# Mixing the pooled channels one branch unit later in the last stage of a hybrid trunk layer

## The chip, the cores and the metric

The kernel is one program that runs on all 8 cores of a Trainium2 chip (two dies of four cores). Each core works on 128 of the 1024 prompt positions and on one of the 8 sample sequences (8 positions), so 136 new positions in all. The cores exchange nothing. The metric is the device time in microseconds of the slowest core.

## The reference

One layer of a causal decoder trunk with three parallel branches (attention A, HGRN2 recurrence B, multi-scale pooling C), each gated, projected, merged and projected again. What matters here is branch C and the merge:

```
# C: trailing means over 2, 4, 8, 16 positions, minus the token, per group of 128 channels
pooled = concat(means) - u
mixed  = einsum('blgc,gcd->blgd', pooled by group, pool_w)     # four 128 x 128 maps
o_c    = mixed * pool_scale
y_c    = o_c * silu(cg)
gates  = sigmoid(mg)                                           # one per branch and channel
merged = gates_a * (y_a @ w_br_a) + gates_b * (y_b @ w_br_b) + gates_c * (y_c @ w_br_c)
x_next = x + rmsnorm(merged @ w_out)
```

## The kernel before

Everything is float32, channels on the 128 partitions and the 136 new positions along the free axis. The weights come as a stream of quarters of 512 KB (two blocks of 128 rows by 512 columns), in the order in which they are used. SyncE (SP) issues them all on one queue, in `load_upto` (line 344), into a ring of 18 places in the last stage: 8 of `w_raw` and 10 of `w_raw_more`. A place is loaded again once TensorE has used its quarter.

The last stage, from line 1730 on, is a list of units, `MERGE`: gate00, gate01, branch00, branch01, gate10, branch10, gate11, branch11, gate20, and so on. In the code a unit name is followed by the branch (0 is B, 1 is C, 2 is A) and by the half of the 1024 output channels. A gate unit and a branch unit of B have four quarters, a branch unit of C or A two. One quarter is 8 matmuls of 128x128 by 128x136, and the profile lists each float32 matmul as two MATMUL records, so that a quarter shows as 16 records and a unit of four quarters as 64. All of these matmuls are issued in one helper, line 386. gate00 is computed at the end of the stage before; the last stage begins on TensorE with gate01.

A unit fills four PSUM banks, taken in turn from a ring of 8 (`banks.take`, which waits until whoever read the bank last has freed it). ScalarE turns a gate unit into `m_gate` by a sigmoid (line 1791). VectorE's `gated_branch` multiplies a branch unit by its gate (line 1821) and, for C and A, adds it to the sum (line 1829).

The pooled channels are prepared on VectorE at the start of the last stage: running sums (line 1841), times the inverse counts `c_count` (line 1847), minus the token (lines 1850 and 1851). Line 1847 waits at its first pass for two transfers, `c_count` and `c_pool_w` (lines 1801 and 1802), which SP issues in the middle of the weight stream, behind the second quarter of branch01 and ahead of its third. Then VectorE raises `pooled_ready` (line 1852), on which TensorE waits for its four mixing matmuls (line 1768, eight records, two PSUM banks). VectorE scales and gates their result into the C part of `y_branches` (line 1858) and raises `yc_ready`, on which TensorE waits ahead of branch10. The tail after the merge is the output projection (line 386), the sum of squares (line 1779) and the normalisation (lines 1874 to 1884).

TensorE and VectorE execute in the written order. Before the change TensorE's order is gate01, branch00, mix, branch01, gate10, branch10; VectorE's is pooled channels, `gated_branch(0, 0)`, the scaling of the mix, `gated_branch(0, 1)` and the rest.

Of the kernel before, what the change touches and what calls it, by code (L numbers as in the profile page):

```python
# [118 lines left out]
MERGE = [("gate", 0, 0), ("gate", 0, 1), ("branch", 0, 0), ("branch", 0, 1)]  # L119
# [42 lines left out]
def build_program(ins, outs):  # L162
# [4 lines left out]
    with ctx:  # L167
# [208 lines left out]
        def light_quarter(pe, name, q, x, apart=True):  # L376


            n = quarter(name, q)
            nq = 4 if name[:3] == "out" else units[name][1]  # L380
            wait_raw(pe, n)
            for m in range(4):
                if q == 0:
                    light_banks[name, m] = banks.take(pe, (name, m), light=apart)
                for k in (2 * q, 2 * q + 1):
                    mm = pe.matmul(light_banks[name, m][:, 0:x(k).shape[-1]], raw_of(n)[:, k % 2, m * P:(m + 1) * P], x(k),  # L386
                                   start=(k == 0), stop=(k == 2 * nq - 1))
                steps.mark(mm, *([(name, m)] if q == nq - 1 else []), *([("used", n)] if m == 3 else []))
# [3 lines left out]
        def light(pe, name, x, apart=True):  # L392
            for q in range(units[name][1]):
                light_quarter(pe, name, q, x, apart)
# [437 lines left out]
        with ExitStack() as scope:  # L832
# [20 lines left out]
            GATES = (("bg0", gate_b, 0), ("bg1", gate_b, 4), ("cg", gate_c, 0), ("ag", gate_a, 0))  # L853
            ORDER = [(name, q) for name in ("bg0", "bg1", "cu", "cg") for q in range(4)]
            GATE_NO = {name: i for i, (name, _, _) in enumerate(GATES)}

            def second(x, n):
# [4 lines left out]
            with nc.Block() as block:  # L862
# [88 lines left out]
                def _(act):  # L951
                    def sigmoids(name):
                        i = GATE_NO[name]
                        if i > 1:
                            act.wait_ge(gate_done, i - 1)
                        for m in range(4):
                            bank = banks.read(act, (name, m))
                            act.activation(sig[i % 2][:, m, :], bank[:, 0:NEW], ACT.Sigmoid).then_inc(sig_ready, 1)
                        _, z, at = GATES[i]
                        for m in range(4):  # L960
                            bank = banks.read(act, (name, m))
                            ins = act.activation(z[:, at + m, :], bank[:, 0:NEW], ACT.Copy)
                            banks.free(ins, (name, m))
# [766 lines left out]
        with ExitStack() as scope:  # L1730
# [21 lines left out]
            with nc.Block() as block:  # L1752
                @block.tensor
                def _(pe):
                    for kind, b, e in MERGE[1:]:
                        if kind == "gate":
                            light(pe, f"gate{b}{e}", x_new)
                            continue
                        if (b, e) == (1, 0):
                            pe.wait_ge(yc_ready, 1)  # L1760
                        light(pe, f"branch{b}{e}", lambda k: y[:, BR[b] + k, :])
                        if (b, e) == (0, 0):
                            pe.wait_ge(pool_in, 32)
                            pe.wait_ge(pooled_ready, 1)
                            for c in range(2):
                                bank = banks.take(pe, ("mix", c))
                                for g in range(2):
                                    mm = pe.matmul(bank[:, g * NEW:(g + 1) * NEW], pw[:, 2 * c + g, :],  # L1768
                                                   pooled[:, 2 * c + g, :], start=True, stop=True)
                                steps.mark(mm, ("mix", c))  # L1770
                    for half in range(2):
                        pe.wait_ge(m_ready, 4 * half + 4)
                        for e in range(2):
                            for q in (2 * half, 2 * half + 1):
                                light_quarter(pe, f"out{e}", q, lambda k: merged[:, k, :])
                    bank = banks.take(pe, "oss")
                    for k in range(KO):
                        pe.wait_ge(o_ready, k + 1)
                        mm = pe.matmul(bank[:, 0:NEW], ones[:, :], o_sq[:, k, :], start=(k == 0), stop=(k == KO - 1))  # L1779
                    steps.mark(mm, "oss")  # L1780
# [30 lines left out]
                def _(dve):  # L1811
                    ch = Chain(dve, "dve")

                    def gated_branch(b, e):
                        i = 2 * b + e
                        u = f"branch{b}{e}"
                        dst = merged[:, 4 * e:4 * e + 4, :] if b == 0 else part[i % 2][:, :, :]
                        for m in range(4):
                            banks.freed(dve, (f"gate{b}{e}", m))
                            bank = banks.read(dve, (u, m))  # L1820
                            ins = dve.tensor_tensor(dst[:, m, :], bank[:, 0:NEW], sig[i % 2][:, m, :], ALU.mult)
                            banks.free(ins, (u, m))
                        for m in range(4):
                            banks.freed(dve, (u, m))
                            dve.sem_inc(gated, 1)
                        if b:
                            x = merged[:, 4 * e:4 * e + 4, :]
                            for m in range(4):
                                ins = dve.tensor_tensor(x[:, m, :], x[:, m, :], dst[:, m, :], ALU.add)
                                if b == 2:  # L1830
                                    ins.then_inc(m_ready, 1)
                                else:
                                    ch.step(ins)
                            ch.wait()
# [16 lines left out]
                    ch.link(dve.tensor_tensor(pooled[:, :, OWN:NEW], pooled[:, :, OWN:NEW], ext_s[:, :, POOL:], ALU.subtract))  # L1851
                    dve.sem_inc(pooled_ready, 1)
                    gated_branch(0, 0)

                    for c in range(2):
                        bank = banks.read(dve, ("mix", c))
# [7 lines left out]
                        banks.freed(dve, ("mix", c))  # L1864
                    ch.wait()
                    dve.sem_inc(yc_ready, 1)
                    for kind, b, e in MERGE[3:]:
                        if kind == "branch":
                            gated_branch(b, e)
                    for k in range(KO):  # L1870
# [93 lines left out]
```

## Time and profile before

| | |
|---|---|
| median of three runs | 664.23 us (lowest 661.60, highest 691.77) |
| the profiled execution | 665.96 us, slowest core 664.4 us from first to last instruction |
| spans of cores 0 to 7 in it | 654.4, 663.0, 660.1, 664.4, 655.6, 664.3, 661.2, 659.2 us |
| TensorE busy on the slowest core | 601.1 us, 90% of the span |
| VectorE, ScalarE, GpSimd busy | 213.6, 165.6, 83.1 us |
| transfers | 90.14 MB, mean 136 GB/s over the span |

The time is that of the slowest core, so what counts is the latest end among eight spans; between the span of the slowest core and the time of the execution lie 1.56 us. The busy shares are means over stages of different kinds; for this change only the last stage, some 95 us, is to be read, core by core.

### The profile page before, as it was taken

The page shows a single profiled execution, that of the slowest core. Times are in us where ns is not written, and L with a number is a line of the kernel's source. Part 1 is how long each engine was busy: PE and PEld are TensorE (multiplying, and loading weights), DVE is VectorE, ACT ScalarE, POOL GpSimd, SP SyncE. Part 2 cuts the span into 40 slices and gives each one's busy share as a digit, 9 for nine tenths or more (in the row PEclk, how much of TensorE's full clock was granted, in tenths as well). Part 3 has the DMA queues.
Part 4 walks back from the last instruction along what each step waited for, and adds up shares of the span by engine and source line. Part 5 has one row for each costly group of instructions (what it writes and reads, how often), then busy time and mean ns, then how long its engine had stood idle before and what let it go on. Part 6 is the DMA issues. An engine that isn't in the chain of part 4 may idle for free. (4 is left out here: it accounts for less than half of the span.)

```text
span 664.4 us, 11336 instructions; the slowest of 8 cores (654.4 to 664.4 us)
## 1 busy us (share of the span) xinstructions
PE 601.1 (90%) x4358; PEld 562.6 (85%) x4358; DVE 213.6 (32%) x378; ACT 165.6 (25%) x314; POOL 83.1 (13%) x41
## 2 busy tenths in 40 slices
PE   3974999999999999899996999999199999889994
PEld 3874999888999888799995999997189999889994
DVE  1489435100153200365361112242353132131214
ACT  3333314101213210020531101423762230101002
POOL 0003404010424000010010000060071400000000
PEclk9977999999999999899999899999779899989998
DMA  7974213000312100365299635676660043999910
GB/s 200 243 268 140 83 32 96 1 33 0 96 34 58 39 0 1 97 197 187 74 138 299 219 91 173 214 212 197 197 208 1 18 127 83 302 342 312 331 51 34
DMA packets 35668, 90.14 MB, mean 136 GB/s; under 512 B 5520, under 2 KB 16016, under 8 KB 35488
## 3 DMA queue, kind: packets, MB, share of 16 engines
q1 hardware_dynamic: 35616, 89.42, 44.9%
q8 instruction: 36, 0.59, 0.4%
q14 instruction: 16, 0.13, 0.1%
HBM read 86.07 MB, written 3.34 MB: 135 GB/s over the span
## 5 line engine op out<-in xcount | busy, mean ns | idle before, releaser
L386 PE MATMUL psum<-xf,w_raw 128*128 128x136 f32 (+1 forms) x896 | 110.6, 284 | 3.5 <-PEq L534 2.1
L386 PEld LDWEIGHTS psum<-xf,w_raw 128*128 128x128 f32 x896 | 107.7, 192 | 5.0 <-issue 4.6
L364 POOL TENSOR_TENSOR w_lo<-w_raw,w_hi 128x1024 fp32r<-128x1024 f32 x26 | 67.3, 2599 | 197.1 <-ACT w_hi L355 196.8
L435 PE MATMUL psum<-w_hi,xc 128*128 128x512 f32 x224 | 73.8, 401 | 0.0
L420 PE MATMUL psum<-xc,w_hi 128*128 128x344 f32 x336 | 62.2, 320 | 0.0
L420 PEld LDWEIGHTS psum<-xc,w_hi 128*128 128x128 f32 x336 | 54.4, 188 | 0.2
L435 PEld LDWEIGHTS psum<-w_hi,xc 128*128 128x128 f32 x224 | 42.1, 188 | 9.5
L435 PE MATMUL psum<-w_lo,xc 128*128 128x512 f32 x112 | 44.3, 395 | 0.0
L355 ACT ACTIVATE w_hi<-w_raw 128x1024 fp32r<-128x1024 f32 x32 | 32.9, 1056 | 37.4 <-PE psum L1371 15.3
L1228 PE MATMUL psum<-xc,a_q_keys 128*128 128x256 f32 (+1 forms) x192 | 39.4, 388 | 0.0
L420 PE MATMUL psum<-xc,w_lo 128*128 128x344 f32 x168 | 35.4, 318 | 0.0
L1228 PEld LDWEIGHTS psum<-xc,a_q_keys 128*128 128x128 f32 x192 | 33.9, 213 | 1.8
L386 PE MATMUL psum<-y_branches,w_raw 128*128 128x136 f32 x192 | 27.0, 304 | 8.1 <-DMA w_raw<-in_weights 8.1
L386 PEld LDWEIGHTS psum<-y_branches,w_raw 128*128 128x128 f32 x192 | 26.0, 212 | 9.5 <-issue 9.5
L453 DVE COPY b_area<-psum 8x512 f32<-8x512 f32 x2 | 1.4, 682 | 100.9 <-PE psum L445 100.9
L420 PEld LDWEIGHTS psum<-xc,w_lo 128*128 128x128 f32 x168 | 28.0, 188 | 0.0
L718 ACT ACTIVATE s_area<-psum 128x512 f32<-128x512 f32 x14 | 8.4, 601 | 76.8 <-PE psum L435 76.8
L1371 PE MATMUL psum<-a_x_u,w_hi 128*128 128x272 f32 x128 | 26.9, 309 | 0.0
L1575 DVE TENSOR_TENSOR a_q_keys<-psum,a_q_keys 128x512 fp32r<-128x512 f32 x16 | 11.1, 692 | 45.4 <-ACT a_q_keys L1421 45.4
L1343 PE MATMUL psum<-a_prob_t,a_x_rows 128*128 128x128 f32 x128 | 24.9, 276 | 0.4 <-ACT a_prob_t_sample L1464 0.4
L435 PEld LDWEIGHTS psum<-w_lo,xc 128*128 128x128 f32 x112 | 21.1, 189 | 4.4
L1345 PE MATMUL psum<-a_prob_t,a_x_rows 128*128 128x128 f32 x128 | 24.7, 275 | 0.0
(264 smaller groups left out, 935.2 us busy)
## 6 DMA issues: line engine op xcount, KB each, us to landing
w_raw<-in_weights SPq DMA_DIRECT2D x112, 512.0 KB, 6.9
w_raw_more<-in_weights SPq DMA_DIRECT2D x24, 512.0 KB, 15.6
s_area<-in_x_c SPq DMA_DIRECT2D x4, 1032.0 KB, 13.6
a_x_rows<-in_x_r SPq DMA_DIRECT2D x4, 1024.0 KB, 14.9
a_v_cached<-in_v_cached SPq DMA_DIRECT2D x1, 1280.0 KB, 8.2
a_k_cached<-in_k_cached SPq DMA_DIRECT2D x2, 512.0 KB, 10.6
a_mask<-in_mask_core SPq DMA_DIRECT2D x1, 720.0 KB, 11.4
y_branches<-in_x_o SPq DMA_DIRECT2D x1, 608.0 KB, 4.7
```

What stands on the lines that cost most here:

```text
L355: act.activation(w_hi[:, s % NQ, :, :], raw_of(n), ACT.Copy).then_inc(hi_ready, 1)
L364: eng.tensor_tensor(w_lo[:, s, :, :], raw_of(n), w_hi[:, s, :, :].bitcast(F32), ALU.subtract).then_inc(lo_ready[who], 1)
L386: mm = pe.matmul(light_banks[name, m][:, 0:x(k).shape[-1]], raw_of(n)[:, k % 2, m * P:(m + 1) * P], x(k), start=(k == 0), stop=(k == 2 * n ...
L420: mm = pe.matmul(out, w_tile(w, name, k, m), x(k)[:, part, :], start=(k == 0 and w is w_hi and part == 0 and not shared), stop=(k == KO - ...
L435: mm = pe.matmul(out, x(k)[:, part, :], w_row(w, name, k), start=(k == 0 and w is w_hi and part == 0), stop=(k == KO - 1 and part == 1))
L453: ch.link(dve.tensor_copy(dst, bank[SLO:SLO + TB, :]))
L718: banks.free(act.activation(dst, bank[:, :], ACT.Copy), ("v", blk, m))
L1228: mm = pe.matmul(out, q2[(k + KO * (2 - g)) % Q2][:, w, j * P:(j + 1) * P], xc[:, k, part, c:c + CLS * n - CLS + 1:CLS], start=(k == 0 and ...
L1343: pe.matmul(out[:, :, j, :], x_r[:, 2 * j, k * P:(k + 1) * P], pt[g][:, 0, j * P:(j + 1) * P], start=True, stop=False)
L1345: mm = pe.matmul(out[:, :, j, :], x_r[:, 2 * j + 1, k * P:(k + 1) * P], pt[g][:, 1, j * P:(j + 1) * P], start=False, stop=True)
L1371: mm = pe.matmul(own[m][:, 0:2 * NEW].rearrange("p (a n) -> p a n", a=2), w_tile(w, u, k, m), xu[:, k, part, 0:m + 2:m + 1, :], start=(k = ...
L1575: banks.free(dve.tensor_tensor(q2[i % Q2][:, 1, :].rearrange(form, j=CLS, h=AH), bank.rearrange("p (h j i) -> p h j i", h=AH, j=CLS), q2[i ...
```

## The change

The mixing matmuls move on TensorE from behind branch00 to behind branch01. On VectorE `gated_branch(0, 1)` moves ahead of the scaling of the mix. Nothing is added, removed or resized, and SP, ScalarE and GpSimd execute what they did.

```
-                        if (b, e) == (0, 0):
+                        if (b, e) == (0, 1):
                             pe.wait_ge(pool_in, 32)
                             pe.wait_ge(pooled_ready, 1)
                             for c in range(2):
...
                     dve.sem_inc(pooled_ready, 1)
                     gated_branch(0, 0)
+                    gated_branch(0, 1)
...
-                    for kind, b, e in MERGE[3:]:
+                    for kind, b, e in MERGE[4:]:
                         if kind == "branch":
                             gated_branch(b, e)
```

TensorE's order at the start of the last stage, before (the first row is gate01; then branch00, the mix, branch01, and gate10 in two rows, since its quarters lie in both rings):

```order
L386 MATMUL psum<-xf,w_raw 128x136 x32
L386 MATMUL psum<-y_branches,w_raw_more 128x136 x32
L1768 MATMUL psum<-c_pooled,c_pool_w 128x136 x4
L386 MATMUL psum<-y_branches,w_raw_more 128x136 x32
L386 MATMUL psum<-xf,w_raw_more 128x136 x16
L386 MATMUL psum<-xf,w_raw 128x136 x16
L386 MATMUL psum<-y_branches,w_raw 128x136 x16
```

The same stretch of TensorE after:

```order
L386 MATMUL psum<-xf,w_raw 128x136 x32
L386 MATMUL psum<-y_branches,w_raw_more 128x136 x64
L1768 MATMUL psum<-c_pooled,c_pool_w 128x136 x4
L386 MATMUL psum<-xf,w_raw_more 128x136 x16
L386 MATMUL psum<-xf,w_raw 128x136 x16
L386 MATMUL psum<-y_branches,w_raw 128x136 x16
```

branch00 and branch01 now stand together, 64 matmuls, ahead of the mix; between the mix and branch10, which needs its result, one unit is left (gate10) where two were.

VectorE's order around the end of the pooled channels, before (`m_merged` is the gated half of branch B, `y_branches` the scaled mix):

```order
L1850 TENSOR_TENSOR c_pooled<-c_pooled,pool_ext 128x4x128
L1851 TENSOR_TENSOR c_pooled<-c_pooled,pool_ext_sample 128x4x8
L1821 TENSOR_TENSOR m_merged<-psum,m_gate 128x136 x4
L1858 SCALAR_TENSOR_TENSOR y_branches<-psum,p_scale,gate_c 128x136 x4
L1821 TENSOR_TENSOR m_merged<-psum,m_gate 128x136 x4
L1821 TENSOR_TENSOR m_part<-psum,m_gate 128x136 x4
```

And after:

```order
L1850 TENSOR_TENSOR c_pooled<-c_pooled,pool_ext 128x4x128
L1851 TENSOR_TENSOR c_pooled<-c_pooled,pool_ext_sample 128x4x8
L1821 TENSOR_TENSOR m_merged<-psum,m_gate 128x136 x8
L1859 SCALAR_TENSOR_TENSOR y_branches<-psum,p_scale,gate_c 128x136 x4
L1821 TENSOR_TENSOR m_part<-psum,m_gate 128x136 x4
```

The four multiplies of branch01 have moved ahead of the four that scale the mix (line 1859 after is line 1858 before).

## Rows read from the trace of the kernel before

**Rows 1.** Span and mean granted clock of four of the eight cores.

```profile
core 0: 654.4 us, clock 0.958
core 1: 663.0 us, clock 0.953
...
core 3: 664.4 us, clock 0.953
...
core 5: 664.3 us, clock 0.953
```

**Rows 2.** Core 3, chain that ended last: start us, us, what.

```profile
564.65 14.60 DMA c_pool_w<-in_pool_w
...
585.99 67.68 PE psum L386 x576
```

**Rows 3.** Core 3, timeline: start us, us, engine line; in brackets idle before, releaser.

```profile
565.52 2.39 SPq L344 DMA_DIRECT2D w_raw_more<-in_weights  x4
...
572.06 7.58 PE L386 MATMUL psum<-y_branches,w_raw_more 128*128 128x136 f32 x64
572.32 0.28 ACT L1791 ACTIVATE m_gate<-psum 128x136 f32<-128x136 f32 x1 [0.18 <-PE psum L386]
579.34 0.29 DVE L1847 TENSOR_TENSOR c_pooled<-c_sum,c_count 128x128 f32<-128x128 f32 x1 [14.11 <-DMA c_pool_w<-in_pool_w]
...
583.57 0.18 DVE L1851 TENSOR_TENSOR c_pooled<-c_pooled,pool_ext_sample 128x32 f32<-128x32 f32 x1
...
584.09 0.92 DVE L1821 TENSOR_TENSOR m_merged<-psum,m_gate 128x136 f32<-128x136 f32 x4 [0.33 <-DVE c_pooled L1851]
584.12 1.87 PE L1768 MATMUL psum<-c_pooled,c_pool_w 128*128 128x136 f32 x8 [4.48 <-DVEq L1852]
...
585.78 8.59 PE L386 MATMUL psum<-y_branches,w_raw_more 128*128 128x136 f32 x64
586.17 0.63 DVE L1858 SCALAR_TENSOR_TENSOR y_branches<-psum,p_scale,gate_c 128x136 f32<-128x136 f32 x2 [0.17 <-DVE y_branches L1858]
...
594.20 3.87 PE L386 MATMUL psum<-xf,w_raw_more 128*128 128x136 f32 x32
```

**Rows 4.** Core 0, timeline of TensorE: branch00, mix, branch01, gate10.

```profile
568.49 7.58 PE L386 MATMUL psum<-y_branches,w_raw_more 128*128 128x136 f32 x64
575.90 1.09 PE L1768 MATMUL psum<-c_pooled,c_pool_w 128*128 128x136 f32 x8
576.83 7.58 PE L386 MATMUL psum<-y_branches,w_raw_more 128*128 128x136 f32 x64
584.25 3.87 PE L386 MATMUL psum<-xf,w_raw_more 128*128 128x136 f32 x32
```

**Rows 5.** Core 1, timeline of TensorE: branch00, mix, gate10.

```profile
572.40 7.58 PE L386 MATMUL psum<-y_branches,w_raw_more 128*128 128x136 f32 x64
582.71 1.16 PE L1768 MATMUL psum<-c_pooled,c_pool_w 128*128 128x136 f32 x8 [2.74 <-DVEq L1852]
...
592.79 3.87 PE L386 MATMUL psum<-xf,w_raw_more 128*128 128x136 f32 x32
```

**Rows 6.** Core 5, timeline of TensorE: branch00 and the first of the mix.

```profile
570.43 7.58 PE L386 MATMUL psum<-y_branches,w_raw_more 128*128 128x136 f32 x64
582.71 0.57 PE L1768 MATMUL psum<-c_pooled,c_pool_w 128*128 128x136 f32 x1 [4.70 <-DVEq L1852]
```

**Rows 7.** Core 3, stretches: busy us of each engine, granted clock, DMA share, GB/s.

```profile
584.00:588.00 4.00, 3.88 (x19) 3.91 (x20) 2.17 (x8) 0.00 (x0) 0.00 (x0) 0.57 1.02 344
...
595.00:654.00 59.00, 59.00 (x512) 59.00 (x511) 11.08 (x39) 6.79 (x24) 0.00 (x0) 1.00 0.65 212
```

**Rows 8.** Core 3, transfers issued at 565.52 and at 567.5: KB, us from issue to landing.

```profile
w_raw_more<-in_weights SPq DMA_DIRECT2D x1, 512.0 KB, 15.0
w_raw_more<-in_weights SPq DMA_DIRECT2D x1, 512.0 KB, 17.4
```

**Rows 9.** Core 6, timeline of TensorE: the mix.

```profile
580.78 2.15 PE L1768 MATMUL psum<-c_pooled,c_pool_w 128*128 128x136 f32 x8 [4.74 <-DVEq L1852]
```

More of the change, by code:

```diff
@@ L1761, in _ @@
                         light(pe, f"branch{b}{e}", lambda k: y[:, BR[b] + k, :])
-                        if (b, e) == (0, 0):
+                        if (b, e) == (0, 1):
                             pe.wait_ge(pool_in, 32)
@@ L1853, in _ @@
                     gated_branch(0, 0)
+                    gated_branch(0, 1)
                     for c in range(2):
@@ L1866, in _ @@
                     dve.sem_inc(yc_ready, 1)
-                    for kind, b, e in MERGE[3:]:
+                    for kind, b, e in MERGE[4:]:
                         if kind == "branch":
```

## The prediction

> **What bounds the kernel now.** I began with the spans of the cores, because the time is that of the slowest: cores 1, 3 and 5 end at 663.0 to 664.4 us, core 0 ten microseconds earlier at 654.4 [rows 1]. Next the chain that ended last on core 3. Read backwards, it is TensorE without a break through the last units, the mixing matmuls, VectorE's work on the pooled channels, and ahead of that a transfer, `c_pool_w`, under way for 14.60 us [rows 2]. So the last stage is not bound by TensorE alone: it stands still once, for a small transfer that queues behind weights. The timeline shows the place. VectorE sits idle 14.11 us until `c_pool_w` has landed, needs until 583.75 us for the pooled channels, and TensorE, which had finished branch00, idles 4.48 us before the mix [rows 3]. Core 5 idles 4.70 us there, core 1 2.74 us [rows 5, 6]. Core 0 does not idle at all: its mix follows branch00 at once [rows 4]. It therefore shows in the same execution what the stage takes without the wait.
>
> The wait costs more than its length. On core 3 the mix behind it takes 1.87 us and branch01 8.59 us, on core 0 1.09 and 7.58 [rows 3, 4]. The stretch from 584 to 588 us explains it: granted clock 0.57, that is, mostly the 1.2 GHz level, behind an engine that had stood still, and 1.00 (2.4 GHz) in the long busy stretch from 595 us on [rows 7].
>
> **The change part by part.**
>
> *The wait on TensorE.* From the start of branch00 to the start of the mix core 0 takes 575.90 - 568.49 = 7.41 us [rows 4], core 3 584.12 - 572.06 = 12.06 [rows 3], core 1 582.71 - 572.40 = 10.31 [rows 5]. The wait is thus worth 4.65 us on core 3 and 2.90 on core 1. After the change branch01 starts where the wait stood. On core 3 that is 572.06 + 7.41 = 579.47, and the mix comes 7.41 us later, at 586.88. The pooled channels are ready at 583.75 [rows 3], 3.1 us before, so the wait is gone, not shortened. On core 5 the same sum gives 570.43 + 14.82 = 585.25 for the mix, against 582.71 when its wait ended [rows 6]: 2.5 us to spare.
>
> *The clock.* Mix and branch01 together (start of the mix to start of gate10) take 8.35 us on core 0 [rows 4], 10.08 on core 3 [rows 3] and 10.08 on core 1 [rows 5]. These 1.73 us go with the pause, since the order behind it is the same work at the higher level. I take all of it. The low end is nothing, if some other pause lowers the clock as before.
>
> *Slots of the weights.* branch01 now runs 585.78 - 579.47 = 6.3 us earlier, and it is its weights that could be late. Their third quarter is issued right behind `c_pool_w`, at 565.52, and lands 15.0 us later, at 580.5 [rows 3, 8]. A quarter takes TensorE 7.41 / 4 = 1.85 us, so the third one is needed at 579.47 + 3.71 = 583.2: 2.7 us to spare. The last of the four issues of that group lands no later than 565.52 + 2.39 + 17.4 = 585.3 [rows 3, 8]; it is the second quarter of gate10, needed at 586.88 + 0.94 + 1.85 = 589.7. After that a quarter of 524 KB at 344 GB/s arrives every 1.5 us, and TensorE uses one in 1.85, so the margin grows. Cost: nothing. The cover is those 2.7 us; if the third quarter landed later than that, each further microsecond would be lost once, up to the 6.38 us gained in all.
>
> *SP's queue.* No issue moves past another. A place is loaded again when TensorE has used it, hence some microseconds earlier from branch01 on; the transfer engines are full at that time anyway (share 1.02 [rows 7]) and merely hold a longer queue.
>
> *VectorE.* Its second group of four multiplies moves ahead of the scaling, so the scaling waits for branch01 to end, as the mix does too. The scaling ended 586.17 + 0.63 - 584.12 = 2.68 us after the mix began [rows 3]. After the change that is 586.88 + 2.68 = 589.6 us. branch10 asks for it after mix and gate10, at 586.88 + 0.94 + 7.41 = 595.2: 5.6 us of cover, which is gate10. The four multiplies themselves take 0.92 us when all is ready [rows 3] and follow branch01 tile by tile, beside the mix. Cost: nothing.
>
> *PSUM banks.* Each unit takes four banks in turn, the mix two. branch01 now takes those of gate01, which ScalarE has read by 572.6 [rows 3], and the mix takes two of branch00, which VectorE frees from 584.09 on, within a microsecond [rows 3] and ahead of 586.88. From gate10 on the turn is the old one. Cost: nothing.
>
> *The sum.* Core 0 takes 654.4 - 568.49 = 85.9 us from the start of branch00 to its end [rows 1, 4]. What follows branch01 is alike on them: from gate10's start to the end 70.2 us on cores 0, 1 and 3 (654.4 - 584.25, 663.0 - 592.79, 664.4 - 594.20). So core 3 ends at 572.06 + 85.9 = 658.0, core 1 at 572.40 + 85.9 = 658.3, core 5 at 570.43 + 85.9 = 656.3 [rows 6]. Of the rest core 6 is the latest today with a span of 661.2, and the 4.74 us it idles before the mix [rows 9] bring it to 656.5 or less; cores 2 and 7 end at 660.1 and 659.2, and bound what a core without a wait could hold up. The slowest is then core 1 and the span falls from 664.4 to 658.3, by 6.1 us. Against the profiled execution's 665.96 us this makes 659.9. That execution lies 1.7 us over the median of 664.23; from the median the same 6.1 us make 658.1. I forecast **658.5 us**, nearer to the median, because that is what runs are compared by. It is 0.9% less, well inside the 2% that I take for the limit of what a measurement of this kernel tells from no change.
>
> **The rivals.**
>
> *The wait moves instead of going* (third quarter of branch01 or pooled channels later than in this profile). For it: the margins are 2.5 to 3.1 us, and both hang on one crowded queue. Against it: the third quarter and the pooled channels hang on the same transfer, so in an execution in which it is late, the wait of the kernel before is longer too, and there is more to gain. With 3 us of the gain lost the time is 661.5.
>
> *The slowest core is not held by this wait.* Core 0 shows that an execution may come without it. If the runs that make the median had it on no late core, the time stays at 662 to 664. Against it: six microseconds separate the late cores' ends from those that they would have without it, and the lowest run of 661.6 is still 3 us over my sum.
>
> *All cores without a pause at a lower clock: slower.* Place: the 75 us from branch00 to the end of the output projection (85.9 less the tail of 664.4 - 585.99 - 67.68 = 10.7 [rows 1, 2]). Today cores 1, 3, 5 and 6 pause in it; afterwards none does. If the denser work lowered the granted clock, each microsecond at 1.2 GHz would cost half a microsecond, so from about 13 us at that level on the 6.4 us are eaten up; 30 us of it give 658.5 + 15 = 673.5. Against it: core 0 ran its stage without a pause at 1.09 and 7.58 us [rows 4], and core 3 held 1.00 over 59 fully busy microseconds while seven other cores worked [rows 7]. The Trainium skill, page "TensorE: Matmul & The Clock Gate", section on the clock gate, has a rule for this side: once three cores of a die run dense matmuls, a limiter on peak current takes the whole die to 13/16 of the clock, so that an all-core kernel should be budgeted at 1.95 GHz. By that rule the 75 us would become 92, some 17 us more, and the time about 676, an estimate. The trace disagrees: its granted clock here is 1.00, not 0.81.
>
> **How the numbers follow.** The forecast (wait and slow spell gone, 655 to 661) 0.77; wait moved (660 to 663) 0.10; no change (662 to 665) 0.08; slower by the clock 0.03 (over the 2% where the spell is longer than 38 us, which I put at 0.02); more gain than worked out 0.02, for instance from a core whose wait in the compared runs was longer. The range runs from the lowest run less the whole gain of core 3 (661.6 - 6.4 = 655.2), with 0.7 for the spread of runs, to 664.5, which takes in the moved wait and most of the case without effect. Faster by over 2% would need 651: 0.02. Slower by over 2% needs 677.5: 0.02, the long spells. Within 2%: 0.96.
>
> **What would show it.** Right: no idle time before the mix on any core; branch01 straight behind branch00 in 7.6 us; mix near 1.1 us; granted clock 1.00 from 565 us to the end of the output projection; `yc_ready` long before branch10; 70.2 us from gate10 to the end. Wrong: idle time on TensorE inside branch01 until a weight quarter lands, or before branch10 until line 1859 (before: 1858); a clock of 0.57 somewhere new; or a slowest core whose branch00 began later than 573 us, in which case the earlier stages decided and not this one.

## The result and the profile after

| | median | lowest to highest | ratio to before |
|---|---|---|---|
| the change, 6 runs | 658.07 us | 655.19 to 675.02 | 0.9925, 95% interval 0.9899 to 0.9950 |

The kernel became faster by 0.75%, some 5 us. The median of the six runs of the kernel before that belong to this comparison is 679.3 us, but four of them are disturbed and left out of the ratio, so that the ratio, not the two medians, is the size of the change; it rests on two runs of before, 661.60 and 664.23. Two later comparisons of the same kernel gave 0.9872 and 0.9904 (below).

The profiled execution took 655.19 us. Its slowest core is core 2, where it was core 3 [rows 1]:

```profile
core 1: 646.4 us, clock 0.966
core 2: 653.7 us, clock 0.957
...
core 5: 653.5 us, clock 0.956
```

The timeline of core 2, the slowest, at the place of [rows 3] (start us, us, engine line, in brackets the idle time before and what ended it):

```profile
560.09 0.70 SPq L1802 DMA_DIRECT2D c_pool_w<-in_pool_w  x1
...
567.50 14.99 PE L386 MATMUL psum<-y_branches,w_raw_more 128*128 128x136 f32 x128
...
575.24 0.29 DVE L1847 TENSOR_TENSOR c_pooled<-c_sum,c_count 128x128 f32<-128x128 f32 x1 [14.56 <-DMA c_pool_w<-in_pool_w]
...
579.47 0.19 DVE L1851 TENSOR_TENSOR c_pooled<-c_pooled,pool_ext_sample 128x32 f32<-128x32 f32 x1
579.99 0.92 DVE L1821 TENSOR_TENSOR m_merged<-psum,m_gate 128x136 f32<-128x136 f32 x4 [0.33 <-PE psum L386]
...
582.33 1.09 PE L1768 MATMUL psum<-c_pooled,c_pool_w 128*128 128x136 f32 x8
...
583.25 3.87 PE L386 MATMUL psum<-xf,w_raw_more 128*128 128x136 f32 x32
...
584.14 0.62 DVE L1859 SCALAR_TENSOR_TENSOR y_branches<-psum,p_scale,gate_c 128x136 f32<-128x136 f32 x2 [0.17 <-DVE y_branches L1859]
...
590.66 3.87 PE L386 MATMUL psum<-y_branches,w_raw 128*128 128x136 f32 x32
```

The transfer is no faster than it was: `c_pool_w` lands at 575.2, 15 us after its issue, and VectorE waits 14.56 us for it, as in [rows 3]. The pooled channels are ready at 579.66. In the old order TensorE would have needed them at 567.50 + 7.41 = 574.91 and idled some 5 us. Now branch00 and branch01 run through as one piece of 128 records, and the mix at 582.33 finds its input ready 2.7 us early. The scaling ends at 584.76, 5.9 us before branch10 asks for it at 590.66.

The chain that ended last on this core no longer goes through VectorE and the transfer, as it did in [rows 2]; it is TensorE from the start of the stage on (start us, us, what):

```profile
560.01 22.48 PE psum L386 x192
582.49 0.93 PE psum L1768 x8
583.41 59.31 PE psum L386 x512
```

And the granted clock of the stretches in which [rows 7] had 0.57 stays at the higher level (busy us of each engine, granted clock, DMA share, GB/s):

```profile
580.00:584.00 4.00, 4.00 (x37) 4.00 (x36) 2.74 (x10) 0.00 (x0) 0.00 (x0) 1.00 1.04 348
584.00:588.00 4.00, 4.00 (x36) 4.00 (x36) 0.62 (x2) 0.00 (x0) 0.00 (x0) 1.00 1.01 326
595.00:640.00 45.00, 45.00 (x390) 45.00 (x390) 8.85 (x32) 4.53 (x16) 0.00 (x0) 1.00 0.71 237
```

### The profile page after: what moved, and what is told of

Read it like the earlier page. It is cut to its first block and busy times, and to the rows that moved or that the text cites. A ratio compares the mean times of both kernels' runs of the same rounds, so it can differ in the third digit from the quotient of the medians.

```text
span 653.7 us, 11336 instructions; the slowest of 8 cores (646.4 to 653.7 us)
## 1 busy us (share of the span) xinstructions
PE 597.7 (91%) x4358; PEld 560.1 (86%) x4358; DVE 212.4 (32%) x378; ACT 165.1 (25%) x314; POOL 82.9 (13%) x41
## 5 line engine op out<-in xcount | busy, mean ns | idle before, releaser
L386 PE MATMUL psum<-xf,w_raw 128*128 128x136 f32 (+1 forms) x896 | 108.7, 282 | 3.3 <-PEq L534 2.1
L386 PEld LDWEIGHTS psum<-xf,w_raw 128*128 128x128 f32 x896 | 106.0, 190 | 4.6 <-issue 4.2
L386 PE MATMUL psum<-y_branches,w_raw 128*128 128x136 f32 x192 | 25.6, 294 | 5.2 <-DMA w_raw<-in_weights 5.1
```

## The experiments

**Theory.** The gain is one wait: TensorE stands still ahead of the mix until a small transfer, queued behind weights, has landed and VectorE has used it; the clock falls behind longer pauses. A unit of 7.41 us put ahead of the mix covers all of it. **Rivals.** The new order is worth something by itself (PSUM banks, VectorE's order); the wait is partly hidden by later waits; earlier stages made the difference.

What all profiles gave is gathered here, worked out for each of the eight cores: the idle time of TensorE ahead of the mix, other idle time in the stage, and the last stage, from the start of branch00 to the end of the core's span.

| kernel | idle ahead of the mix | other idle time | last stage | ratio to before (95% interval) |
|---|---|---|---|---|
| before | 0 to 4.74 us | none | 85.9 to 93.9 us | |
| before, again | 0.78 to 4.99 | none | 86.9 to 93.9 | 0.9995 (0.9959 to 1.0031) |
| the change | none | none | 85.9 to 86.2 | 0.9925 (0.9899 to 0.9950) |
| the change, second time | none | none | 85.9 to 86.0 | 0.9872 (0.9855 to 0.9890) |
| the change, third time | none | none | 85.9 to 86.0 | 0.9904 (0.9869 to 0.9939) |
| old order, transfers earlier | none | none | 85.9 to 86.0 | 0.9905 (0.9882 to 0.9928) |
| old order, transfers later | 6.84 to 10.62 | none | 95.1 to 98.7 | 1.0098 (1.0073 to 1.0122) |
| the change, transfers earlier | none | none | 85.9 to 86.0 | 0.9901 (0.9870 to 0.9931) |
| the change, transfers later | 0 to 5.03 | none | 85.9 to 93.9 | 0.9975 (0.9951 to 0.9999) |
| TensorE's half alone | none | 0.99 in gate10 | 87.1 to 87.4 | 0.9934 (0.9911 to 0.9958) |
| VectorE's half alone | 0 to 4.63 | 0.70 in gate10 | 87.2 to 93.7 | 1.0005 (0.9985 to 1.0025) |
| mix one unit later still | none | 1.60 ahead of branch10 | 87.7 to 88.0 | 0.9946 (0.9926 to 0.9967) |

**The cause, taken away in another way.** The order of the units is the old one; SP ends the stage before four quarters earlier in the weight stream, so that `c_count` and `c_pool_w`, which are issued at the start of the last stage, have 2 MB less ahead of them.

```
-                load_upto(sp, last("gate00") + NR + 2)
+                load_upto(sp, last("gate00") + NR - 2)
```

> The order of units is that of the kernel before; only the two small transfers c_count and c_pool_w are issued four weight quarters (2 MB) earlier in the queue. Theory (TensorE waits for a transfer that queues behind weights, and all of the gain is that wait with the slow spell behind it): c_pool_w lands about 4 x 1.5 = 6 us earlier, the 3 to 5 us of idle time ahead of the mix are gone on every core, mix near 1.1 us and branch01 near 7.6 us, ratio to before about 0.992, the same as for the change. Rival (the order of the units is itself worth something, by PSUM banks or by VectorE): ratio 0.997 to 1.000 although the idle time is gone. Rival (weights become late instead): idle time inside branch00 or branch01 until a w_raw_more lands.

Measured: 658.47 us, ratio 0.9905. Timeline of its slowest core, 5:

```profile
562.71 0.43 SPq L1802 DMA_DIRECT2D c_pool_w<-in_pool_w  x1
...
568.26 0.29 DVE L1847 TENSOR_TENSOR c_pooled<-c_sum,c_count 128x128 f32<-128x128 f32 x1 [4.97 <-DMA c_pool_w<-in_pool_w]
...
570.12 7.58 PE L386 MATMUL psum<-y_branches,w_raw_more 128*128 128x136 f32 x64
...
577.54 1.09 PE L1768 MATMUL psum<-c_pooled,c_pool_w 128*128 128x136 f32 x8
578.46 7.58 PE L386 MATMUL psum<-y_branches,w_raw_more 128*128 128x136 f32 x64
```

The transfer lands within 5.6 us of its issue instead of 14.60 [rows 2], the mix follows branch00 at once, and its 1.09 and 7.58 us are those of core 0 in [rows 4]. With TensorE and VectorE in the old order the last stage is as short as with the change. The order of the units is thus worth nothing by itself, which refutes that rival; what counts is that the pooled channels are there.

**The cause, made larger.** Old order, the two transfers four quarters later:

```
+                    load_upto(sp, last("gate00") + NR + 6)
                     sp.dma_start(count[:, :, :], A["count_core"]).then_inc(pool_in, 16)
```

> The order of units is that of the kernel before; c_count and c_pool_w are issued four weight quarters later in the queue. Theory (the wait lies on the path that sets the end, microsecond for microsecond): c_pool_w lands about 6 us later than before, the idle time ahead of the mix grows from 0 to 5 us to about 6 to 11 us on all cores, and the time by 6 to 8 us, the slow spell now on every core: ratio 1.009 to 1.013, 669 to 672 us. Rival (the wait is partly hidden, since later units wait for weights anyway): idle time grows, the time by less than 3 us, ratio under 1.005.

Measured: 670.85 us, ratio 1.0098, or 6.5 us. Timeline of its slowest core, 4:

```profile
570.07 7.58 PE L386 MATMUL psum<-y_branches,w_raw_more 128*128 128x136 f32 x64
...
583.49 0.29 DVE L1848 TENSOR_TENSOR c_pooled<-c_sum,c_count 128x128 f32<-128x128 f32 x1 [20.25 <-DMA c_pool_w<-in_pool_w]
...
588.27 2.15 PE L1768 MATMUL psum<-c_pooled,c_pool_w 128*128 128x136 f32 x8 [10.62 <-DVEq L1853]
...
590.21 8.27 PE L386 MATMUL psum<-y_branches,w_raw_more 128*128 128x136 f32 x64
```

The slowest core waits 10.62 us where it waited 4.48 [rows 3], some 6 us more, and the time grew by as much; nothing later swallowed it. The wait lies on the path that sets the end.

**How far the cover reaches.** The change, with the two transfers four quarters later (the same line as above, in the changed kernel).

> The change, with the two small transfers issued four weight quarters later. With the order before, that placing left 6.8 to 10.6 us of idle time ahead of the mix. Theory (the unit that has been put ahead covers 7.41 us and no more): idle time ahead of the mix 0 to 3.4 us, by core; last stage 86 to 90 us; ratio 0.993 to 0.998. Rival (the new order is free of the transfer altogether): no idle time, ratio 0.9915.

Measured: 666.39 us, ratio 0.9975. Core 5, the one that waits longest:

```profile
568.63 14.99 PE L386 MATMUL psum<-y_branches,w_raw_more 128*128 128x136 f32 x128
...
583.45 0.29 DVE L1848 TENSOR_TENSOR c_pooled<-c_sum,c_count 128x128 f32<-128x128 f32 x1 [21.65 <-DMA c_pool_w<-in_pool_w]
...
588.65 2.15 PE L1768 MATMUL psum<-c_pooled,c_pool_w 128*128 128x136 f32 x8 [5.03 <-DVE m_merged L1822]
...
590.60 5.52 PE L386 MATMUL psum<-xf,w_raw_more 128*128 128x136 f32 x32
```

The cover is used up and the wait is back, with the slow spell behind it (gate10's first half 5.52 us for 3.87). I had expected up to 3.4 us of it; core 5 waited 5.03, since the transfer landed 14.8 us after the start of branch00 there (583.4 - 568.63) where the kernel with the old order had shown 13.3 at most. The idle time ends 0.4 us after `pooled_ready`, by the first multiplies of branch00 (the bracket names line 1822): the mix now takes banks that those have to free, which costs only where the pooled channels come late.

**The two halves.** TensorE's part alone, then VectorE's alone (the two places of the diff, one at a time).

> TensorE's half of the change alone: the mix behind branch01 on TensorE, while VectorE still scales the mix ahead of the multiplies of branch01. Theory: the wait ahead of the mix is gone as in the change, but the multiplies of branch01 begin only some 1.7 us behind the mix, and gate10, which needs two banks of branch01 some 0.9 us after its start, idles about 1 to 1.2 us for them: ratio 0.994. If VectorE's order is worth nothing: no idle time inside gate10, ratio 0.9925 like the change.

Measured: 660.11 us, ratio 0.9934. Core 3, its slowest:

```profile
584.46 1.09 PE L1768 MATMUL psum<-c_pooled,c_pool_w 128*128 128x136 f32 x8
...
585.39 1.09 PE L386 MATMUL psum<-xf,w_raw_more 128*128 128x136 f32 x8
586.00 0.63 DVE L1858 SCALAR_TENSOR_TENSOR y_branches<-psum,p_scale,gate_c 128x136 f32<-128x136 f32 x2 [0.17 <-DVE y_branches L1858]
587.03 0.92 DVE L1821 TENSOR_TENSOR m_merged<-psum,m_gate 128x136 f32<-128x136 f32 x4 [0.40 <-DVE y_branches L1858]
...
587.47 3.02 PE L386 MATMUL psum<-xf,w_raw_more 128*128 128x136 f32 x24 [0.99 <-DVE m_merged L1821]
```

gate10 stops after its first two tiles until the multiplies of branch01, now behind the scaling, have freed a bank. The last stage is some 1.2 us longer than with the whole change, on every core; it is the stage that shows this, since the interval of the ratio overlaps with two of the three of the change. VectorE's half is what keeps this from happening.

> VectorE's half of the change alone: the multiplies of branch01 ahead of the scaling of the mix, with the mix still behind branch00 on TensorE. Theory: the wait ahead of the mix stays (0 to 5 us by core), and gate10, which now takes the two banks of the mix some 0.9 us after its start, idles about 0.5 us until the scaling has freed them: ratio 1.000 to 1.001. If VectorE's order were what helps: ratio under 0.996.

Measured: 667.69 us, ratio 1.0005. Core 4, its slowest:

```profile
583.32 2.15 PE L1768 MATMUL psum<-c_pooled,c_pool_w 128*128 128x136 f32 x8 [4.63 <-DVEq L1852]
...
593.33 1.09 PE L386 MATMUL psum<-xf,w_raw_more 128*128 128x136 f32 x8
...
595.11 3.35 PE L386 MATMUL psum<-xf,w_raw_more 128*128 128x136 f32 x24 [0.70 <-DVE y_branches L1859]
```

The old wait stays and a new stop of 0.70 us joins it in gate10, for the mirror reason: the banks of the mix. On its one core without the old wait (core 2) the last stage is 87.2 us, 1.3 more than 85.9. The times could not tell this from no change.

**One unit further.** The mix behind gate10, directly ahead of branch10:

```
-                        if (b, e) == (0, 1):
+                        if (kind, b, e) == ("gate", 1, 0):
```

(gate units go through the same lines for it.)

> The change taken one unit further: the mix behind gate10, directly ahead of branch10, which needs its scaled result. Theory (the cover of gate10 is what makes the move free): branch10 idles from the end of the mix until the scaling has ended, 2.7 - 0.9 = 1.7 us, up to 2 us, on every core; the rest as in the change: ratio 0.995, 1.7 us slower than the change. Rival (any order behind branch00 is alike): no idle time there, ratio 0.9925.

Measured: 661.5 us, ratio 0.9946. Core 5, its slowest:

```profile
594.80 1.09 PE L1765 MATMUL psum<-c_pooled,c_pool_w 128*128 128x136 f32 x8
...
596.34 0.63 DVE L1856 SCALAR_TENSOR_TENSOR y_branches<-psum,p_scale,gate_c 128x136 f32<-128x136 f32 x2 [0.17 <-DVE y_branches L1856]
...
597.50 3.94 PE L386 MATMUL psum<-y_branches,w_raw 128*128 128x136 f32 x32 [1.60 <-DVEq L1864]
```

branch10 idles 1.60 us on every core for the scaling, and the last stage is some 1.9 us longer than with the change; here too it is the stage that shows it and not the ratio. The place chosen by the change is the last one at which the result of the mix is still covered.

**Both remedies.** The change with the transfers earlier as well.

> The change, and the two small transfers issued four weight quarters earlier as well. Theory (there is one wait, and either remedy takes away all of it): no more than either alone, ratio 0.990 to 0.992, last stage 85.9 us on every core. Rival (each takes a part): ratio 0.985 or less.

Measured: 661.6 us, ratio 0.9901. There is one wait; either remedy takes all of it away, and no version here beats the change.

**Size.** The changed kernel twice more, and the kernel before against itself.

> The changed kernel once more, beside more runs of the kernel before. Theory: 6 us of 664, ratio 0.9905 to 0.992, stage from branch00 to the end 85.9 to 86.0 us on every core whatever the landing of c_pool_w. Rival (the first comparison was carried by earlier stages that happened to end sooner): ratio 0.996 to 1.000.

Measured: 659.87 us, ratio 0.9872: outside what the sum gives, on the far side from the rival.

> The changed kernel a third time, to tell whether the size of the gain differs between groups of runs (0.9925 and 0.9872 so far, with intervals that do not meet). If the gain is the wait of the slowest cores, 4.6 to 8 us by core in the first profile, the ratio lies between 0.987 and 0.993, last stage 85.9 to 86.0 us on every core. Rival (part of one of the two ratios came from elsewhere): ratio outside that, above 0.995 or below 0.985.

Measured: 661.09 us, ratio 0.9904.

> The kernel before, unchanged, against itself: what two groups of runs of one kernel differ by, and a second profile of the wait in the old order. Theory (the size of the wait differs by core and execution with the landing of c_pool_w, and is a term of the time): ratio 0.998 to 1.002; idle time ahead of the mix 0 to 5 us by core; last stage of each core = 85.9 us + its wait + 0 to 3.5 us of slow clock. If the wait of the first profile was typical core by core, the slowest core here again waits 2.5 to 5 us.

Measured: 666.72 us, ratio 0.9995. Its core 1, one of the two slowest (664.2 and 664.4 us), shows the old wait again:

```profile
572.03 7.58 PE L386 MATMUL psum<-y_branches,w_raw_more 128*128 128x136 f32 x64
583.95 1.92 PE L1768 MATMUL psum<-c_pooled,c_pool_w 128*128 128x136 f32 x8 [4.34 <-DVEq L1852]
585.66 8.54 PE L386 MATMUL psum<-y_branches,w_raw_more 128*128 128x136 f32 x64
594.03 3.87 PE L386 MATMUL psum<-xf,w_raw_more 128*128 128x136 f32 x32
```

By the sum of the prediction this core would end at 572.03 + 85.9 = 657.9 without the wait and be the slowest, a gain of 6.5 us. The same core waited 2.74 us in the first profile [rows 5]: core by core the wait is not a constant, but the late cores of both executions have it at 2.7 to 5 us.

## Why the prediction was right or wrong

*The wait is gone, not shortened.* Right, on all 24 cores of the three profiles of the change. The margin forecast from the tightest core, 2.5 us, was 2.7 us on the slowest core after, the smallest of the 24. One reading of the trace was off: cores 1, 3, 5 and 6 are not the only ones that pause. In the profile of the kernel before core 2 idles 3.06 us ahead of the mix, core 7 2.61 and core 4 1.06, all but core 0; the ends of cores 2 and 7 were thus not those of cores without a wait. With 85.9 us from their branch00 they would end at 656.8 and 654.6, under the 658.3 of core 1, so the sum does not change.

*The clock.* Right in kind: with the pause the slow spell went too, mix 1.09 us and granted clock 1.00 to the end of the output projection. The size of 1.73 us was not general. From the start of the mix to the start of gate10 cores 1, 3, 6 and 7 of the kernel before lost 1.7 us against core 0, but cores 2 and 4 only 0.1, and core 5 3.0. On core 5 the last stage took 664.3 - 570.43 = 93.9 us, 8.0 more than without the wait, of which 4.9 are the wait (582.71 - 570.43 - 7.41 [rows 6]) and 3.0 the clock.

*Weights and SP's queue.* Right: no idle time in branch01 in any profile of the change.

*VectorE and the banks.* Cost nothing, as forecast, with 5.9 us of cover for the scaling against 5.6. What the prediction did not see is that VectorE's half is needed: it priced that move at nothing, and without it TensorE's half loses some 1.2 us in the last stage, by way of two banks.

*The sum.* The last stage was forecast at 85.9 us and took 85.9 to 86.2. The time of 658.5 us stands against 658.07, and that is in part luck: the base of 664.23 us was the median of three runs only, and the same kernel had medians of 664.35, 667.99 and 667.12 us in the later comparisons, the first of these on one chip and the other two on another.

The step that failed is the size, "the span falls from 664.4 to 658.3, by 6.1 us". Measured were 0.75, 1.28 and 0.96%, that is 5.0, 8.5 and 6.4 us, against 0.9%; the first two intervals do not meet, and the second excludes the forecast. The term that is mis-sized is the wait with its clock, 4.65 + 1.73 us on core 3, which was taken from one execution as if it were fixed: by core it was worth 0 to 8.0 us in the two profiles of before. The sum took a second term from that one execution, the latest start of branch00 at 572.40 us. In the profiles of the five runs without the wait (and without a new stop) the latest core began it at 567.58 to 574.02 us.

Where that start is the same, the sum holds: in the second profile of the change the latest core began branch00 at 572.44 us and ended at 658.4, 6.0 us under the 664.4 of before. Those five runs have ratios of 0.9872 to 0.9925, with 0.9904 in the middle, so that 0.9% is typical of the gain, though one comparison by itself gave as much as 1.28%. The smallest gain rests on two runs of before, of which the lower, 661.60 us, lies under every later run of that kernel (661.78 and more). Whether the largest met slower cores with longer waits stays open, since each comparison has one profile.

*What the two profiled executions differ by.* Their spans differ by 10.7 us, more than the change is worth. The rest comes from ahead of it: the latest core began branch00 at 572.40 us before [rows 5] and at 567.58 after, with the same program up to there. Comparing the two spans alone would have nearly doubled the gain. What makes the earlier stages end some 5 us apart in two executions stays open.

*The rivals.* The wait did not move; the slowest cores were held by it; the clock did not fall in the longer stretch without a pause. On this last rival core 2 after was busy for all of 45 us from 595 us on at a granted 1.00. The rule from the Trainium skill ("TensorE: Matmul & The Clock Gate", the section on the clock gate) that three cores of a die with dense matmuls bring it to 13/16 did not show in this stage.

## What to carry to other kernels

Where an engine waits for a short chain that begins with a small transfer, look at what stands ahead of that transfer in its queue and at which independent unit could run in the wait: either remedy alone gave all of the gain, and both together no more. Move the step until its consumer's cover is just kept, and move its partner on the other engine with it, since the PSUM banks tie the two orders together. Size such a gain from the stage (85.9 us without the wait, on every core) and give it the spread of the wait over cores and executions, not the value of one core.

## What the runs showed of the hardware

Pauses of about the same length were followed by either level of the clock. Core 2 of the kernel before, busy throughout the 8 us before it, idled 3.06 us and went on at a granted 1.00, the 2.4 GHz level:

```profile
581.57 1.17 PE L1768 MATMUL psum<-c_pooled,c_pool_w 128*128 128x136 f32 x8 [3.06 <-DVEq L1852]
582.57 7.58 PE L386 MATMUL psum<-y_branches,w_raw_more 128*128 128x136 f32 x64
```

Core 7 of the change with the later transfers, busy throughout the 15 us before it, idled 2.09 us and then took 5.54 us for 32 records, at a granted 0.55 from 592.4 to 596 us, mostly the 1.2 GHz level:

```profile
591.38 1.17 PE L1768 MATMUL psum<-c_pooled,c_pool_w 128*128 128x136 f32 x8 [2.09 <-DVE m_merged L1822]
592.38 5.54 PE L386 MATMUL psum<-xf,w_raw_more 128*128 128x136 f32 x32
```

So a pause of 2 to 3 us cost nothing beyond its length or 1.7 us more, and one of 4.2 to 5 us cost 1.7 to 3.0 more. The longest was no dearer: behind its 10.62 us core 4 of the old order with the later transfers lost 1.7 us (mix to gate10 10.05 us against 8.35 on core 0 [rows 4]).

The same 256 KB transfer, at the same place of the queue, took 9.2 to 14.8 us from issue to landing on the eight cores of the profile of before, and 4.8 to 7.1 us on those of the run with 2 MB less ahead of it.
